# Prologue of a diffusion / mLSTM layer: the order in which SyncE loads token tiles and modulation weights

## The chip, the cores and the metric

One core of one Trainium2 chip. The metric is the device time of one execution in microseconds; a kernel's time is the median over its runs.

## The reference, cut to what matters

One layer over 1024 latent tokens and 128 context tokens, model width 1024, all in float32. The part that the change touches is the head of the layer:

```python
ada = jax.nn.silu(cond) @ p['w_ada'] + p['b_ada']      # (1, 1024) @ (1024, 6144)
sh1, sc1, g1, sh2, sc2, g2 = jnp.split(ada, 6, axis=-1)
h = modulate(layer_norm(x), sh1, sc1)                  # layer_norm(x) * (1 + sc1) + sh1
proj = h @ p['w_in']
```

`cond` is one vector for the latent tokens and another for the context tokens. Behind it come a pooling mixer, a bidirectional chunkwise mLSTM, an output projection, a gated convolutional feed-forward network and two post-norm residuals; the outputs are the tokens of both groups and the final mLSTM state.

## The kernel before, in words

Tokens stand in nine tiles of 128 (eight latent, one context), each 128 x 1024 float32, 512 KB. Every engine has a program written out by hand, with semaphores between them.

SyncE issues the loads (lines 361 to 420). First come seven small ones of vectors (`rowsv`). Then `load_ada1(i)` (line 374) loads block i of the first 2048 columns of `w_ada`, 1024 x 256 elements, 1024 KB, into a ring of six buffers; blocks 6 and 7 wait until TensorE is done with blocks 0 and 1 (`pe_ada`). `load_x0(t)` (line 380) loads token tile t; three semaphores go round over the nine tiles, so from tile 3 on SyncE first waits until tile t - 3 has landed. The two are interleaved by hand in lines 386 to 405, with the convolution taps (`rowsd`), the gate weights (`wgr`) and the gate bias between and behind them. After them SyncE issues four loads of projection weights (`raw`), the stabiliser row and the pooling factors (`invt`), and then waits at lines 421 and 422 until all nine tiles of `h1lo` are written.

TensorE (lines 657 to 677) runs eight blocks. In block i it first transposes the result row of block i - 1, which waits for ScalarE's copy (`arow_ready`), then, for i = 3, 5 and 7, the eight 128 x 128 blocks of a normalised token tile (0, 1 and 2; `x_transposes`), for i = 6 the taps, and then multiplies the two condition vectors with the eight row blocks of weight block i (line 646; 16 instructions in the trace). Behind block 7 come the last two transposes (`pe_adaT`), the transposes of token tiles 3 to 5, the first gate group (line 690, 24 products, which needs h1 of tiles 0 to 2 and `wglo`), the transposes of tiles 6 to 8, and the other gate groups.

ScalarE (lines 1057 to 1070) makes the SiLU of the condition vectors, and for each block copies the result row out of PSUM. Ahead of the copy of block 6 it also copies the taps (`dwc`), which waits for TensorE's transposes of them in block 6, and rounds the gate weights to `wghi` (line 1068). Then it modulates the first half of each transposed tile (`hm`, line 1079), rounds the tile to `h1hi` (line 1084) and, behind tile 4, prepares the first two units of projection weights (`whi`, line 1055).

VectorE (lines 1533 to 1561) works on the token tiles strictly in order. Its loop over t takes the statistics of tile t (lines 1536 to 1539, waiting for the load) and then normalises tile t - 1 in place (line 1543, waiting for POOL's `rstd`). Only behind the ninth normalisation does it wait for `pe_adaT`, add the bias (`adaT`, line 1555) and make 1 + scale (`ada1p`, line 1561). ScalarE's and its own modulation wait for that.

POOL computes `rstd` for each tile (line 1289). Between tiles 3 and 4 it waits for `wghi` and makes `wglo`:

```python
if t == 3:
    pool.wait_ge(wghi_ready, 1)
    sub_hi(wglo[:, :, :], wgr[:, :, :], wghi[:, :, :]).then_inc(wglo_ready, 1)
```

Later it makes `h1lo`, the part of each modulated tile that the rounding left over (line 1284).

Of the kernel before, what the change touches and what calls it, by code (L numbers as in the profile page):

```python
# [15 lines left out]
NT = T // P  # L32
# [32 lines left out]
ADA1_RING = 6  # L65
# [22 lines left out]
def layer(nc, x_prompt, x_sample, c, state_C, state_n, state_m, c_ctx, w_ada, b_ada, w_in, b_gates,  # L88
          w_qk_conv, hn_g, w_pool, pool_scale, w_out, ln1_g, ln1_b, w_up, w_dw, b_dw, w_down,
          ln2_g, ln2_b, inv_count, y_prompt, y_sample, new_C, new_n, new_m, scan_rows, gate_rows, pool_out, x1_rows):  # L90
    with ExitStack() as stack, nc.allow_non_contiguous_dma(reason="normaliser column of the state, stabiliser rows"):
# [193 lines left out]
        def x_rows(x_s, x_p, t):  # L285
            return x_s[0, t * P:(t + 1) * P, :] if t < LT else x_p[0, :, :]
# [75 lines left out]
        def _(sp):  # L362
# [11 lines left out]
            def load_ada1(i):  # L374
                if i >= ADA1_RING:
                    sp.wait_ge(pe_ada, i - ADA1_RING + 1)
                sp.dma_start(adaw1[:, i % ADA1_RING, :, :], ada_v[:, :, i * AC:(i + 1) * AC]
                             ).then_inc(ada1_in[i % ADA1_RING], 16)

            def load_x0(t):  # L380

                if t >= 3:
                    sp.wait_ge(x_in[t % 3], 16 * (t // 3))
                sp.dma_start(xt[:, t, :], x_rows(x_sample, x_prompt, t)).then_inc(x_in[t % 3], 16)

            load_ada1(0)
            load_ada1(1)
            load_x0(0)
            load_ada1(2)
            load_x0(1)  # L390
            load_ada1(3)
            load_x0(2)
            load_ada1(4)
            load_ada1(5)
            taps_v = w_dw[0].rearrange("a b (f e) -> (a b f) e", e=P)
            for j in range(2):
                sp.dma_start(rowsd[0:NTAP * FT // 2, j, :],
# [1 line left out]
            sp.dma_start(wgr[:, :, :], w_in[0, :, 5 * H * P:5 * H * P + NGATE].rearrange("(k p) n -> p k n", p=P)  # L399
                         ).then_inc(wg_in, 16)  # L400
            load_ada1(6)
            load_x0(3)
            load_ada1(7)
            for t in range(4, NT):
                load_x0(t)
            sp.dma_start(bgate[:, :], b_gates[0].partition_broadcast(P)).then_inc(bg_in, 16)

            proj_v = w_in[0].rearrange("(k p) n -> p k n", p=P)
# [192 lines left out]
            for g in range(NG):  # L601
# [4 lines left out]
                if g > 0:  # L606
                    for i in range(GT - 1):
                        store_y((g - 1) * GT + i)
                    for i in range(GT):
                        t = g * GT + i  # L610
# [15 lines left out]
        def _(pe):  # L626
# [94 lines left out]
            def misc_job(job):  # L721
# [11 lines left out]
                elif kind == "mcol":  # L733
                    pe.wait_ge(mrow_ready, 1)
                    mm(ps[:, 7, 0:1], mrow[0:1, :], one11[0:1, :], start=True, stop=True).then_inc(pe_mcol, 1)
                elif kind == "tok":
                    pe.wait_ge(exps_ready, 1)
                    for j, src in enumerate((Ac, Wr, enm)):
                        nc.tensor.transpose(ps[:, 7, j * P:(j + 1) * P], src[:, :], ident[:, :])
                    mm(ps[:, 7, 3 * P:4 * P], bc(gcol[:, 4:5], [P, P]), ident[:, :], start=True, stop=True).then_inc(pe_tok, 1)  # L740
                elif kind == "v":
                    _, h, part = job
                    pe.wait_ge(tok_ready, 1)
                    pe.wait_ge(tile_out, H + h + 1)
                    if jobs_done["v"]:
                        pe.wait_ge(v_ready, jobs_done["v"] + 1)
                    for ck in range(4 * part, min(4 * part + 4, NT)):
                        last = nc.tensor.transpose(ps[:, 7, (ck % 4) * P:(ck % 4 + 1) * P], qk[:, h, chunk(ck)], ident[:, :])
                    last.then_inc(pe_v, 1)
                    jobs_done["v"] += 1  # L750
                elif kind == "pool":
                    _, g, part = job
                    pe.wait_ge(v_ready, 13)
                    pe.wait_ge(wpl_in, 16)
                    pe.wait_ge(pool_y, g + 1)
                    if jobs_done["pool"]:
                        pe.wait_ge(po_ready, jobs_done["pool"])
                    mm(ps[:, 7, 0:GN], wpl[:, g, :], qk[:, H + g, grp(part)], start=True, stop=True).then_inc(pe_pool, 1)
                    jobs_done["pool"] += 1
# [1359 lines left out]
```

## Time and profile before

| | |
|---|---|
| median of 3 runs | 1645.95 us (1644.61 to 1651.24) |
| profiled execution, its span from first to last instruction | 1644.4 us |
| TensorE products busy | 1423.7 us (87%) |
| VectorE busy | 977.9 us (59%) |
| POOL busy | 664.0 us (40%) |
| ScalarE busy | 419.0 us (25%) |
| DMA | 154.86 MB, mean 94 GB/s |
| mean granted TensorE clock | 0.942 of full speed |

Of the profiled execution's own time the span is all that is given; it lies 1.5 us under the median of the runs. The engines' shares are averages over stages with different limits; the stage that is touched here is the first 80 us. The span starts with the first instruction, and all times below count from there.

### The profile page before, as it was taken

What the parts mean: (1) busy time and instruction counts of PE and PEld (TensorE: products, weight loads), DVE (VectorE), ACT (ScalarE), POOL (GpSimd) and SP (SyncE); (2) the same over time, 40 slices, a digit from 0 to 9 for tenths busy, and PEclk for the clock granted to TensorE, in tenths of its full rate; (3) what the DMA queues carried; (4) which work ended last, traced back from release to release, by engine and by line L of the source; (5) the groups of instructions that cost most, each with busy time, mean ns of one, the idle gap of its engine ahead of it and who ended that gap; (6) DMA issues with size and microseconds to landing.
All of it is one profiled execution on the core that took longest, in us unless ns stands there. A gap on an engine that the chain in (4) does not pass through costs nothing.

```text
span 1644.4 us, 20713 instructions
## 1 busy us (share of the span) xinstructions
PE 1423.7 (87%) x7423; PEld 1252.8 (76%) x7423; DVE 977.9 (59%) x1476; ACT 419.0 (25%) x663; POOL 664.0 (40%) x468
## 2 busy tenths in 40 slices
PE   7776589997986686756999999999999999998993
PEld 2576579886986555556999999999999877666762
DVE  2689977876688656775556566566565511512416
ACT  1520112342111323243111211211211233333331
POOL 1668930033343246642222222222222245675674
PEclk9797789998999799877999999999999999999997
DMA  9231133443324443331111111111111333335341
GB/s 310 57 97 58 58 99 101 140 151 94 93 78 167 109 147 124 98 111 48 43 45 38 45 39 44 45 38 45 38 45 41 136 117 121 104 114 176 112 169 73
DMA packets 158519, 154.86 MB, mean 94 GB/s; under 512 B 10920, under 2 KB 128772, under 8 KB 158212
## 3 DMA queue, kind: packets, MB, share of 16 engines
q1 hardware_dynamic: 158179, 149.48, 29.2%
q0 software_dynamic: 288, 4.72, 0.7%
q8 instruction: 29, 0.48, 0.1%
q14 instruction: 23, 0.18, 0.0%
HBM read 139.34 MB, written 14.83 MB: 94 GB/s over the span
## 4 chain that ended last, share of the span: by engine, by line
PE 62%; DVE 17%; POOL 8%; DMA 5%; ACT 4%; issue 3%; SPq 1%; ACTq 0%; DVEq 0%; POOLq 0%
PE ps L1005 33%; PE ps L1033 11%; PE ps L715 10%; DVE aacc L1712 4%; POOL wlo L1284 3%; PE ps L959 2%; DMA raw<-in_w_out 2%; DMA raw<-in_w_down 1%; DVE stats L1889 1%; ACT hm L1197 1%; DVE aacc L1710 1%; DVE wlo L1573 1%; ACT whi L1255 1%; PE ps L680 1%; PE ps L859 1%
## 5 line engine op out<-in xcount | busy, mean ns | idle before, releaser
L1284 POOL TENSOR_TENSOR wlo<-raw,whi 128x512 fp32r<-128x512 f32 x190 | 287.1, 1511 | 625.8 <-ACT whi L1228 411.5
L1005 PE MATMUL ps<-h2hi,whi 128*128 128x384 f32 x1032 | 346.8, 336 | 2.0 <-ACT gs L1233 2.0
L1005 PE MATMUL ps<-h2hi,wlo 128*128 128x384 f32 x1032 | 346.8, 336 | 0.0
L1005 PE MATMUL ps<-h2lo,whi 128*128 128x384 f32 x1032 | 346.8, 336 | 0.0
L2010 DVE SCALAR_TENSOR_TENSOR acc<-gs,taps,acc 128x945 f32<-128x945 f32 (+2 forms) x176 | 234.6, 1333 | 6.2
L1005 PEld LDWEIGHTS ps<-h2hi,whi 128*128 128x128 f32 x1032 | 194.0, 188 | 2.3 <-issue 2.3
L1005 PEld LDWEIGHTS ps<-h2lo,whi 128*128 128x128 f32 x1032 | 194.0, 188 | 0.0
L1005 PEld LDWEIGHTS ps<-h2hi,wlo 128*128 128x128 f32 x1032 | 194.0, 188 | 0.0
L2047 DVE TENSOR_TENSOR wlo<-raw,whi 128x512 fp32r<-128x512 f32 x65 | 54.9, 844 | 222.7 <-ACT whi L1255 222.6
L1033 PE MATMUL ps<-whi,ushi 128*128 128x512 f32 x396 | 164.9, 416 | 21.2 <-POOL wlo L1284 8.5
L715 PE MATMUL ps<-h1hi,whi 128*128 128x384 f32 x480 | 171.3, 357 | 0.0
L715 PE MATMUL ps<-h1lo,whi 128*128 128x384 f32 x480 | 163.7, 341 | 0.0
L715 PE MATMUL ps<-h1hi,wlo 128*128 128x384 f32 x480 | 163.5, 341 | 0.0
L1033 PE MATMUL ps<-whi,uslo 128*128 128x512 f32 x396 | 158.0, 399 | 0.0
L1033 PE MATMUL ps<-wlo,ushi 128*128 128x512 f32 x396 | 157.1, 397 | 0.0
L1228 ACT ACTIVATE whi<-raw 128x512 fp32r<-128x512 f32 x88 | 55.7, 633 | 391.0 <-PE ps L1005 383.8
L1712 DVE SCALAR_TENSOR_TENSOR aacc<-adaw,colv,aacc 128x256 f32<-128x256 f32 x224 | 142.9, 679 | 3.4
L1055 ACT ACTIVATE whi<-raw 128x512 fp32r<-128x512 f32 x90 | 56.2, 629 | 326.3 <-PE ps L715 224.5
L1255 ACT ACTIVATE whi<-raw 128x512 fp32r<-128x512 f32 x130 | 82.2, 632 | 202.8 <-PE ps L1033 191.4
L1033 PEld LDWEIGHTS ps<-whi,ushi 128*128 128x128 f32 x396 | 75.0, 189 | 64.6 <-POOL wlo L1284 32.5
L2004 DVE COPY taps<-dwc 128x9 f32 (+1 forms) x22 | 5.3, 242 | 183.2 <-ACT gs L1233 183.2
L1573 DVE TENSOR_TENSOR wlo<-raw,whi 128x512 fp32r<-128x512 f32 x53 | 62.7, 1184 | 83.9 <-ACT whi L1055 83.5
(243 smaller groups left out, 2260.9 us busy)
## 6 DMA issues: line engine op xcount, KB each, us to landing
raw<-in_w_down SPq DMA_DIRECT2D x132, 256.0 KB, 2.6
raw<-in_w_up SPq DMA_DIRECT2D x88, 256.0 KB, 2.9
adaw<-in_w_ada SPq DMA_DIRECT2D x32, 512.0 KB, 3.8
raw<-in_w_out SPq DMA_DIRECT2D x48, 256.0 KB, 4.1
raw<-in_w_in SPq DMA_DIRECT2D x40, 256.0 KB, 4.2
adaw<-in_w_ada SPq DMA_DIRECT2D x8, 1024.0 KB, 10.0
Dm<-scan_rows SPq DMA_DIRECT2D x18, 256.0 KB, 4.7
x_rows<-yt SPq DMA_DIRECT2D x9, 512.0 KB, 3.1
```

Source lines behind the costliest of these rows:

```text
L715: last = mm(ps[:, bank, 0:GN], a[:, n % 2, k * P:(k + 1) * P], b[:, kk, grp(g)], start=(kk == 0 and a is whi and b is h1hi), stop=(kk == K ...
L959: last = mm(ps[:, bank, :], a[:, k, chunk(g * GT + i)], b[:, n % 2, :], start=(k == 0 and a is mixhi and b is whi), stop=(k == KT - 1 and ...
L1005: last = mm(ps[:, 3 * (q // 2) + g, 0:GN], a[:, q % 2, k * P:(k + 1) * P], b[:, kk, grp(g)], start=(kk == 0 and a is whi and b is h2hi), s ...
L1033: last = mm(ps[:, bank, :], a[:, q // 2, i * P:(i + 1) * P], b[:, q % 2, :], start=(first and q < 2 and a is ushi and b is whi), stop=(fin ...
L1055: fn(whi[:, n % 2, :], raw[:, n % RAWN, :], ACT.Copy).then_inc(whi_ready, 1)
L1228: fn(whi[:, m % 2, :], raw[:, m % 4, :], ACT.Copy).then_inc(whi_ready, 1)
L1255: fn(whi[:, m % 2, :], raw[:, m % 4, :], ACT.Copy).then_inc(whi_ready, 1)
L1284: return nc.gpsimd.tensor_tensor(out, full, hi_part.bitcast(F32), ALU.subtract)
L1573: tt(wlo[:, n % 2, :], raw[:, n % RAWN, :], whi[:, n % 2, :].bitcast(F32), ALU.subtract).then_inc(wlo_dve, 1)
L1712: last = stt(aacc[:, w, :], adaw[:, n % 2, k, :], s_col, aacc[:, w, :], ALU.mult, ALU.add)
L2010: step(stt(lat3[1][:, ro, co], lat3[0][:, ri, ci], taps[:, tap:tap + 1], lat3[1][:, ro, co], ALU.mult, ALU.add), 3 + m)
L2047: tt(wlo[:, m % 2, :], raw[:, m % 4, :], whi[:, m % 2, :].bitcast(F32), ALU.subtract).then_inc(wlo_dve, 1)
```

## The change

SyncE issues the loads of all nine token tiles first, then weight blocks 0 to 5, then what stood behind them in the same order as before, with weight blocks 6 and 7 next to each other. The waits inside `load_x0` and `load_ada1` stay. Nothing else is changed (sixteen empty lines at the head of the file go, so line numbers fall by 16).

```diff
-            load_ada1(0)
-            load_ada1(1)
-            load_x0(0)
-            load_ada1(2)
-            load_x0(1)
-            load_ada1(3)
-            load_x0(2)
-            load_ada1(4)
-            load_ada1(5)
+            for t in range(NT):
+                load_x0(t)
+            for i in range(ADA1_RING):
+                load_ada1(i)
             taps_v = w_dw[0].rearrange("a b (f e) -> (a b f) e", e=P)
             for j in range(2):
                 sp.dma_start(rowsd[0:NTAP * FT // 2, j, :],
@@ -399,10 +378,7 @@
             sp.dma_start(wgr[:, :, :], w_in[0, :, 5 * H * P:5 * H * P + NGATE].rearrange("(k p) n -> p k n", p=P)
                          ).then_inc(wg_in, 16)
             load_ada1(6)
-            load_x0(3)
             load_ada1(7)
-            for t in range(4, NT):
-                load_x0(t)
             sp.dma_start(bgate[:, :], b_gates[0].partition_broadcast(P)).then_inc(bg_in, 16)
```

## Rows read from the trace of the kernel before

**Rows 1.** The page's head.

```profile
span 1644.4 us, 20713 instructions
```

**Rows 2.** Timeline of SyncE's queue, 0 to 120: start, us, queue, line, operation, count.

```profile
40.72 2.83 SPq L413 DMA_DIRECT2D raw<-in_w_in  x4
...
44.46 1.65 SPq L420 DMA_DIRECT2D invt<-in_inv_count  x1
80.16 0.37 SPq L423 DMA_DIRECT2D wpl<-in_w_pool  x1
```

**Rows 3.** Chain that ended last, 0 to 170: start, us, engine or DMA, line.

```profile
3.41 5.34 DMA adaw<-in_w_ada
...
28.17 10.43 DMA xt<-in_x_sample
38.62 1.30 DVE stats L1536 x2
...
62.34 6.57 PE ps L690 x24
```

**Rows 4.** Timeline of TensorE over the eight blocks; brackets: idle before, and releaser.

```profile
8.89 5.47 PE L646 MATMUL ps<-adaw,colv 128*2 128x256 f32 x16 [3.37 <-DMA adaw<-in_w_ada]
...
15.03 3.62 PE L646 MATMUL ps<-adaw,colv 128*2 128x256 f32 x16
...
19.32 3.62 PE L646 MATMUL ps<-adaw,colv 128*2 128x256 f32 x16
...
38.85 3.62 PE L646 MATMUL ps<-adaw,colv 128*2 128x256 f32 x16
...
48.24 0.28 PE L654 MATMUL ps<-ident,arow 2*128 2x2 f32 x2 [0.47 <-ACT arow L1070]
...
53.65 1.94 PE L639 MATMUL ps<-ident,xt 128*128 128x128 f32 x8 [5.14 <-ACT hm L1079]
```

**Rows 5.** The same timeline, VectorE and POOL, 39 to 52.

```profile
39.56 0.46 POOL L1284 TENSOR_TENSOR wglo<-wgr,wghi 128x128 fp32r<-128x128 f32 x1 [3.65 <-ACT wghi L1068]
...
40.42 1.05 POOL L1289 TENSOR_TENSOR rstd<-mv,neghalf 128x1 f32<-128x1 f32 x1 [0.40 <-DVE mv L1539]
...
42.61 0.80 DVE L1543 TENSOR_SCALAR xt<-xt,mv,rstd 128x1024 f32<-128x1024 f32 x1
...
44.96 0.80 DVE L1543 TENSOR_SCALAR xt<-xt,mv,rstd 128x1024 f32<-128x1024 f32 x1
...
50.89 0.81 DVE L1543 TENSOR_SCALAR xt<-xt,mv,rstd 128x1024 f32<-128x1024 f32 x1 [0.44 <-POOL rstd L1289]
51.62 0.18 DVE L1555 TENSOR_TENSOR adaT<-ps,colv 128x32 f32<-128x32 f32 x1
```

**Rows 6.** The DMA view, 36 to 39 us; packet counts are cumulative from the smallest.

```profile
DMA packets 340, 1.19 MB, mean 396 GB/s; under 512 B 39, under 2 KB 54, under 8 KB 340
```

**Rows 7.** Stretches: PE, PEld, DVE, ACT, POOL busy, then granted clock, DMA share, GB/s.

```profile
8.50:20.50 12.00, 10.69 (x42) 3.83 (x43) 4.02 (x9) 0.75 (x2) 1.60 (x2) 1.00 1.08 367
...
50.20:53.60 3.40, 0.00 (x0) 0.00 (x0) 2.89 (x9) 1.52 (x5) 0.66 (x1) 0.50 0.01 2
...
62.30:67.20 4.90, 4.86 (x16) 2.30 (x17) 3.75 (x9) 4.87 (x11) 4.61 (x2) 0.50 0.02 3
```

**Rows 8.** The tile view of the token tiles, 0 to 60: landing times and waits.

```profile
  DVE stats L1536: 28.5, 5
...
DMA to landing us min/median/max: 3.8/8.6/11.7
```

**Rows 9.** The DMA view, 30 to 46: transfers by line, size, us to landing.

```profile
xt<-in_x_prompt SPq DMA_DIRECT2D x1, 512.0 KB, 5.3
```

**Rows 10.** The same timeline, first gate group and ScalarE beside and behind it.

```profile
62.62 0.53 PE L690 MATMUL ps<-h1lo,wghi 128*16 128x384 f32 x1
62.94 0.53 PE L690 MATMUL ps<-h1hi,wglo 128*16 128x384 f32 x1
...
64.79 1.13 ACT L1055 ACTIVATE whi<-raw 128x512 fp32r<-128x512 f32 x2
...
69.82 1.50 ACT L1079 ACTIVATE hm<-ps,adaT,ada1p 128x128 f32<-128x128 f32 x4 [1.40 <-PE ps L639]
```

## The prediction

> **What bounds the kernel now.** I read the page's head first: a span of 1644.4 us [rows 1]. Only the first 80 us concern this change, because SyncE's queue is the only thing that it touches, and that queue stands still from about 46 until 80.16, when the last tile of h1lo is written (line 422) [rows 2]. Whatever the prologue loses or gains up to there is handed on whole to all that follows. I then read the chain of waits over the prologue [rows 3]. It begins with the landing of the first modulation weights, goes through TensorE's first blocks, crosses to a load of a token tile that ends at 38.6, and from there runs through VectorE's normalisation into the modulation. So two streams nearly meet there, and both have to be timed.
>
> TensorE's stream: eight blocks of 16 products start with the first weights at 8.89 and end with the last two transposes at 48.24 + 0.28 = 48.52 [rows 4], 39.6 us. A plain block takes 4.29 us from start to start (15.03 to 19.32), of which 3.62 are products; the transposes of a token tile come on top in three of them. Only the first block waits for a DMA.
>
> VectorE's stream: nine rounds of statistics and normalisation; at full pace one takes 2.35 us (42.61 to 44.96). The last normalisation starts at 50.89, and only behind it comes adaT at 51.62 [rows 5]. TensorE had been ready 3.1 us earlier: VectorE sets the end.
>
> **The change, part by part.** It adds and removes no transfer: nine token tiles of 512 KB and eight weight blocks of 1024 KB, issued by SyncE before and after. Only their order changes, with everything behind them in SyncE's queue.
>
> *The first weights land later.* They now stand behind nine tiles, 9 x 524,288 B = 4.72 MB. The rate for such tiles: from 36 to 39 us 286 of the 340 packets are larger than 2 KB, which only the tiles have, and 396 GB/s were moved [rows 6]. That gives 11.9 us. The stretch from 8.5 to 20.5, mostly weights, shows 367 [rows 7]; at that rate it would be 12.9, and as far above 396 as that lies below, 425, it would be 11.1. I take 11.9, the row with the same transfers. The Trainium skill (DMA: Bandwidth & Descriptors, section Where 436 GB/s comes from) says that a load from HBM is bound at about 358 GB/s for one core. By that figure the tiles would take 13.2 us, and the sum below would be 11.7 us instead of 10.4; the measured 396 speaks against it.
>
> *Three tiles in flight.* Each tile from the fourth on is issued only when the one three before it has landed (line 383), and the weights stand behind that. Three tiles are 4.0 us of data. If an issue takes 3.8 us to land, the shortest for a tile in the trace [rows 8], the transfers hide the wait and it costs nothing. If it takes 5.3, as the last tile did with the projection weights beside it [rows 9], the ninth tile ends after two such rounds and three tiles of data: 2 x 5.3 + 4.0 = 14.6 us, 2.7 more. I take zero, since the tiles now have the queue to themselves; 2.7 goes into the range.
>
> *TensorE's stream moves as a block.* First block at 8.89 + 11.9 = 20.8. Weights then land every 2.9 us (1.05 MB at 367 GB/s [rows 7]), under the block's 4.29, so no later block waits. Blocks 6 and 7 reuse buffers: SyncE waits for the first and second block's end, 14.36 + 11.9 = 26.3 and 30.5, and needs the data at 38.85 + 11.9 = 50.8 and later [rows 4]: nothing. The end of the stream: 48.52 + 11.9 = 60.4.
>
> *VectorE's waits go, and POOL's takes their place.* Before, VectorE sat 28.5 us waiting for tiles [rows 8]. Now all nine have landed by about 17 to 18 us. But it can't run through them. POOL computes the reciprocal deviation, and after that of tile 3 it waits for ScalarE's wghi, which ScalarE makes in its step for block 6 (lines 1062 to 1068, 1290 to 1292). Before, that wait ended at 39.56, just ahead of VectorE's need at 40.42 [rows 5]. Now it moves with TensorE's stream, to 51.5. Queued behind it on POOL: the reciprocals of tiles 4 to 8; on VectorE: the normalisation of tile 4 and with it every later round and adaT. The wglo subtraction ends at 40.02 + 11.9; the reciprocal of tile 4 takes 1.05, so the normalisation of tile 4 starts at 41.1 + 11.9 = 53.0. From there the rounds are what they were: 42.61 to 51.62, 9.0 us, mostly busy. adaT at 62.0, still behind TensorE's 60.4. The shift of adaT is 62.0 - 51.6 = 10.4 us: of the 11.9 only 1.5 is given back, not the 3.1 that VectorE was late by.
>
> *What follows adaT.* The h1 stage up to 80 us uses nothing that a DMA brings late: the projection weights were issued by 43.6 us [rows 2], the same bytes stand ahead of them now, and ScalarE first uses them at 64.8 [rows 10]. If that cover of 20 us went, ScalarE would wait in tile 4. The stage moves by 10.4.
>
> *The clock.* The first 16 products took 5.47 us, every later 16 3.62 [rows 4]: the first were slow, and the engine sped up on the way. The later start could catch more or less of this: between 3.62 (-1.9 us) and twice that, 7.2 (+1.8), as the two levels are 1.2 and 2.4 GHz. The first gate group ran its 24 products in 6.57 us [rows 3], at the low level (granted 0.50) for the first 4.9 [rows 7]. At the low level throughout it would be 24 x 0.32 = 7.7 (+1.1), 0.32 being the step from product to product there; at the high level 3.8, of which only 1.4 can be gained, ScalarE's idle time behind it [rows 10]. I take zero for both, as what goes before each is nearly the same.
>
> Sum: +11.9 - 1.5 = **+10.4 us**. Against the profiled execution: 1644.4 + 10.4 = 1654.8. The median of the runs is 1.5 above that span, so 1645.95 + 10.4 = **1656.4**.
>
> **The rivals.**
>
> *TensorE alone sets the end* (chance 0.07). If POOL's wait is off the path, only 3.1 comes back: 11.9 - 3.1 = +8.8, 1654.8. For it: TensorE's end is only 1.6 us before VectorE's by my reckoning. Against it: the order on POOL is fixed by the code.
>
> *Three in flight throttle the tiles* (0.15): +10.4 + 2.7 = +13.1, 1659.1. For it: the tile that VectorE saw at 38.62 had been issued at 28.17 or a little after [rows 3], so landings can come late even at full rate.
>
> *The clock stays up* (0.15). TensorE's idle time ahead of the h1 transposes shrinks from 5.1 us (48.52 to 53.65 [rows 4]) to 3.6. If the granted clock then never falls ahead of the gate group, 1.4 comes back: +9.0, 1655.0. The Trainium skill (TensorE: Matmul & The Clock Gate, Part 1) ties the clock to how busy the engine has recently been, which is the rule this rival would go by. Against it: before, the clock was already at 0.50 from 50.2 [rows 7], only 1.7 us into the idle stretch.
>
> *The late start is hidden* (0.05), the side on which it is not slower. Place: the six blocks from the first to the one that releases POOL. They took 8.89 to 38.85, 30.0 us, 5.0 each with transposes and the round trip through ScalarE. If TensorE could work them off as fast as weights land, every 2.9 us, 12.6 us would come back: 10.4 - 12.6 = -2.2, 1643.8. It decides where a block takes 3.3 us or less (30.0 - 10.4 = 19.6, by six) for no loss at all, and 4.6 or less for one inside what can be measured. Against it: 3.62 of each block is products, and the wait for ScalarE between blocks stays in the program.
>
> My forecast has 0.58.
>
> **How the numbers follow.** The unknown costs move the sum from 10.4 - 0.8 (tile rate) - 1.9 - 1.4 = +6.3 to 10.4 + 2.7 + 1.8 + 1.1 = +16.0; not all come together. The range, 1651.5 to 1662, takes in nearly all of it. A measurement of this kernel can tell about 0.5%, 8.2 us, from no change. The forecast's lower tail (0.09 of its 0.58), half of the first and third rival and most of the last lie inside that: same 0.23. Faster 0.02, out of the last rival's lower end. Slower 0.75.
>
> **What the changed profile would show.** The first product on adaw at 20.8 (20 to 23.5); a stretch of tile loads at 390 to 410 GB/s with no gaps; no wait of a later block for a DMA; POOL's wglo at about 51.5 and VectorE idle ahead of the normalisation of tile 4 with POOL's reciprocal as the releaser; adaT at 62.0 and the last h1lo near 90. I am wrong if the first product comes before 19 us (a queue that doesn't serve in order), if adaT follows the last TensorE transpose directly, or if the stretch behind 90 us differs in length from before.

## The result and the profile after

The changed kernel takes 1659.32 us (median of 6 runs, 1656.9 to 1663.43), the kernel before beside it 1647.39: a ratio of 1.0073, 95% interval 1.005 to 1.0096, or 12.0 us. Its profiled execution has a span of 1661.7 us and took 1663.4; that of before had 1644.4, so the two profiles lie 17.3 us apart, 5 more than the medians. Where those 5 come from is a question of its own, answered below as far as it can be.

The chain of waits of the kernel after, 0 to 180 us (start, duration, what), against [rows 3]:

```profile
4.29 5.93 DMA xt<-in_x_sample
10.23 4.76 DMA xt<-in_x_sample
15.38 8.16 DMA adaw<-in_w_ada
23.68 5.13 PE ps L622 x16
...
54.01 0.45 POOL wglo L1260
54.46 0.52 POOL rstd L1265
55.00 0.81 DVE xt L1519
...
62.21 1.06 POOL rstd L1265
```

Tile 2 is issued at 4.29 and has landed at 10.2; only then can SyncE issue tile 5, which lands at 15.0, and only then tile 8 and, at 15.38, the first weights. They land at 23.54 (15.38 + 8.16), where they were there at 8.75. From there the chain goes through TensorE's blocks and ScalarE's wghi to 54.0. The last part is POOL's: wglo, the reciprocal of tile 4, the normalisation of tile 4, and on to the last tile. A token tile's load no longer stands in front of VectorE's rounds.

The timeline of the same stretch, against [rows 4] and [rows 5] (the same instructions, with line numbers lower by 24, since 16 empty lines and 8 others are gone ahead of them):

```profile
23.68 5.12 PE L622 MATMUL ps<-adaw,colv 128*2 128x256 f32 x16 [18.30 <-DMA adaw<-in_w_ada]
...
29.47 3.62 PE L622 MATMUL ps<-adaw,colv 128*2 128x256 f32 x16
...
53.29 3.62 PE L622 MATMUL ps<-adaw,colv 128*2 128x256 f32 x16
...
54.01 0.45 POOL L1260 TENSOR_TENSOR wglo<-wgr,wghi 128x128 fp32r<-128x128 f32 x1 [38.11 <-ACT wghi L1044]
54.41 1.43 POOL L1265 TENSOR_TENSOR rstd<-mv,neghalf 128x1 f32<-128x1 f32 x2
55.00 0.81 DVE L1519 TENSOR_SCALAR xt<-xt,mv,rstd 128x1024 f32<-128x1024 f32 x1 [35.54 <-POOL rstd L1265]
...
62.68 0.28 PE L630 MATMUL ps<-ident,arow 2*128 2x2 f32 x2 [0.47 <-ACT arow L1046]
63.29 0.81 DVE L1519 TENSOR_SCALAR xt<-xt,mv,rstd 128x1024 f32<-128x1024 f32 x1 [0.44 <-POOL rstd L1265]
64.02 0.18 DVE L1531 TENSOR_TENSOR adaT<-ps,colv 128x32 f32<-128x32 f32 x1
```

The bracket of 55.00 is the line to read: VectorE stood idle for 35.5 us, though its last tile had landed by 20.2 (issued at 15.01, 5.2 us to landing), and POOL released it. TensorE's stream ended at 62.96, adaT came 1.1 us behind it. So most of adaT's delay is TensorE's own: without POOL's wait adaT could have come 1.1 us sooner, not more. The tile view of the token tiles says the same in sums, against [rows 8]:

```profile
  POOL rstd L1265: 36.0, 2
  DMA xt<-in_x_sample: 5.6, 1
...
DMA to landing us min/median/max: 3.3/4.8/5.9
```

SyncE's restart, its first load behind the h1 stage (in which the nine tiles are modulated and rounded), comes at 91.75, against 80.16 [rows 2]: 11.6 us.

```profile
91.75 0.37 SPq L399 DMA_DIRECT2D wpl<-in_w_pool  x1
```

### The profile page after: what moved, and what is told of

Its sections match the earlier page's. It is cut to its first block, busy times and chain, and to the rows that moved or that the text cites. A ratio compares the mean times of both kernels' runs of the same rounds, so it can differ in the third digit from the quotient of the medians.

```text
span 1661.7 us, 20713 instructions
## 1 busy us (share of the span) xinstructions
PE 1423.9 (86%) x7423; PEld 1254.1 (75%) x7423; DVE 979.4 (59%) x1476; ACT 418.8 (25%) x663; POOL 660.5 (40%) x468
## 4 chain that ended last, share of the span: by engine, by line
PE 62%; DVE 18%; POOL 7%; DMA 5%; ACT 4%; issue 3%; SPq 1%; ACTq 0%; DVEq 0%; POOLq 0%
PE ps L981 32%; PE ps L1009 11%; PE ps L691 9%; DVE aacc L1688 5%; POOL wlo L1260 3%; PE ps L935 2%; DMA raw<-in_w_out 2%; PE ps L622 1%; DMA raw<-in_w_down 1%; DVE stats L1865 1%; ACT hm L1173 1%; DVE wlo L1549 1%; DVE aacc L1686 1%; PE ps L835 1%; PE ps L851 1%
## 5 line engine op out<-in xcount | busy, mean ns | idle before, releaser
L2023 DVE TENSOR_TENSOR wlo<-raw,whi 128x512 fp32r<-128x512 f32 x65 | 54.9, 845 | 222.1 <-ACT whi L1231 222.0
L1009 PE MATMUL ps<-whi,ushi 128*128 128x512 f32 x396 | 165.1, 417 | 20.8 <-POOL wlo L1260 8.4
L1688 DVE SCALAR_TENSOR_TENSOR aacc<-adaw,colv,aacc 128x256 f32<-128x256 f32 x224 | 154.1, 729 | 3.4
L1549 DVE TENSOR_TENSOR wlo<-raw,whi 128x512 fp32r<-128x512 f32 x53 | 58.8, 1111 | 88.4 <-ACT whi L1031 88.2
```

The lines of the kernel that those rows point to most:

```text
L1009: last = mm(ps[:, bank, :], a[:, q // 2, i * P:(i + 1) * P], b[:, q % 2, :], start=(first and q < 2 and a is ushi and b is whi), stop=(fin ...
L1549: tt(wlo[:, n % 2, :], raw[:, n % RAWN, :], whi[:, n % 2, :].bitcast(F32), ALU.subtract).then_inc(wlo_dve, 1)
L1688: last = stt(aacc[:, w, :], adaw[:, n % 2, k, :], s_col, aacc[:, w, :], ALU.mult, ALU.add)
L2023: tt(wlo[:, m % 2, :], raw[:, m % 4, :], whi[:, m % 2, :].bitcast(F32), ALU.subtract).then_inc(wlo_dve, 1)
```

## The experiments

Each is an edit of the changed kernel unless it says otherwise. The table has, from each profile, the start of the first product on adaw, adaT, SyncE's restart, and the stretch from there to the first scan load (the first load of `Dm`, line 459 before, 435 after); then the ratio to the kernel before with its interval.

| kernel | first product | adaT | restart | stretch | ratio |
|---|---|---|---|---|---|
| before | 8.89 | 51.62 | 80.16 | 306.6 | |
| after | 23.68 | 64.02 | 91.75 | 311.9 | 1.0073 (1.005 to 1.0096) |
| e1_again | 24.32 | 64.58 | 92.27 | 308.9 | 1.0079 (1.0051 to 1.0107) |
| e12_after_third | 23.76 | 64.03 | 91.76 | 308.9 | 1.0067 (1.0043 to 1.0092) |
| e2_no_tile_wait | 21.41 | 61.60 | 89.26 | 308.8 | 1.0061 (1.0038 to 1.0084) |
| e3_wglo_late | 23.87 | 63.49 | 91.87 | 305.9 | 1.0072 (1.0051 to 1.0093) |
| e5_three_first | 13.42 | 55.00 | 83.33 | 306.5 | 1.0091 (1.0067 to 1.0115) |
| e9_three_again | 12.95 | 53.16 | 80.85 | 311.9 | 1.002 (0.9996 to 1.0045) |
| e6_six_first | 20.02 | 60.87 | 88.84 | 309.1 | 1.0065 (1.0048 to 1.0083) |
| e8_before_late | 8.76 | 51.79 | 80.25 | 306.3 | 1.0006 (0.9993 to 1.0018) |
| e10_before_again | 8.69 | 51.62 | 80.20 | 306.3 | 1.0003 (0.9981 to 1.0025) |
| e7_even_only | 8.81 | 50.08 | 78.24 | 309.2 | 1.0004 (0.9992 to 1.0016) |
| e4_even_late | 8.75 | 48.60 | 77.05 | 306.0 | 0.9983 (0.9969 to 0.9997) |
| e11_even_late_again | 8.86 | 48.79 | 77.30 | 306.1 | 0.997 (0.9954 to 0.9985) |

### Do three tiles in flight throttle the loads?

```diff
-                if t >= 3:
-                    sp.wait_ge(x_in[t % 3], 16 * (t // 3))
-                sp.dma_start(xt[:, t, :], x_rows(x_sample, x_prompt, t)).then_inc(x_in[t % 3], 16)
+                sp.dma_start(xt[:, t, :], x_rows(x_sample, x_prompt, t)).then_inc(x_in[t // 3], 16)
...
-                norm_stats(xt[:, t, :], t % 4, t, var_ready, x_in[t % 3], 16 * (t // 3 + 1))
+                norm_stats(xt[:, t, :], t % 4, t, var_ready, x_in[t // 3], 48)
```

> The changed kernel, with SyncE no longer waiting for tile t - 3 before it issues tile t; the tiles share a semaphore by threes, and VectorE waits for all three of a group. Theory A (three in flight throttle): the tiles then load at 396 GB/s without gaps, the first product on adaw comes at 20.8 instead of 23.7, SyncE's restart behind the h1 stage moves from 91.8 to 88.9, and the kernel gains 2.9 us against the changed one. Theory B (the mean rate of such loads at the start of the program is lower, or the queue's order delays the weights whatever the waits): the first product stays at 23 or later, and nothing is gained.

The first product came at 21.41, where the three profiles of the changed kernel have 23.68 to 24.32 (2.3 to 2.9 us), and the restart at 89.26 against 91.75 to 92.27 (2.5 to 3.0 us). The times, 1.0061 against 1.0067 to 1.0079, point the same way but can't tell it. The DMA view of 9 to 16 us shows it directly; first the kernel after:

```profile
GB/s 398 398 351 445 398 375 258 351 281 328 304 421 421 328 328 234 164 117 281 257 374 421 328 398 258 211 375 234 211 258 234 234 234 258 351 374 328 328 351 351
DMA packets 603, 2.20 MB, mean 314 GB/s; under 512 B 67, under 2 KB 67, under 8 KB 603
```

and then the kernel without the wait:

```profile
GB/s 374 375 257 281 398 421 375 398 398 351 398 421 445 445 445 421 398 398 398 398 445 468 445 398 398 398 398 398 445 468 445 421 398 398 375 398 445 445 398 492
DMA packets 779, 2.85 MB, mean 407 GB/s; under 512 B 84, under 2 KB 84, under 8 KB 779
```

Apart from the smallest packets (67 and 84), only 4 KB rows move in both, and those are token tiles; weights have rows of 1 KB. With the wait the rate falls in holes to 117 GB/s and averages 314; without it 407. Theory A holds, with most of its size: 21.41 instead of the 20.8 it gave. The Trainium skill (DMA: Bandwidth & Descriptors, section Where 436 GB/s comes from) puts the bound of an HBM load at about 358 GB/s, one core's half of its stack; 407 over 7 us on one core lies above it, so here the measurement decides.

### Does POOL's wait hold VectorE?

```diff
             for t in range(NT):
...
-                if t == 3:
-                    pool.wait_ge(wghi_ready, 1)
-                    sub_hi(wglo[:, :, :], wgr[:, :, :], wghi[:, :, :]).then_inc(wglo_ready, 1)
+            pool.wait_ge(wghi_ready, 1)
+            sub_hi(wglo[:, :, :], wgr[:, :, :], wghi[:, :, :]).then_inc(wglo_ready, 1)
```

> The changed kernel, with POOL's wait for wghi and its wglo moved behind the ninth reciprocal. Theory (POOL's wait holds VectorE): VectorE finishes all nine tiles by about 30 us and adaT follows TensorE's last transpose directly, near 63.0 where the changed kernel had 64.0; SyncE's restart at 90.7 to 90.8 instead of 91.8. Rival (POOL's wait is beside the path): adaT stays at 64.0. With 1 us out of 1659 the times can't tell the two apart, the profile can.

The timeline of VectorE in that kernel:

```profile
27.89 0.81 DVE L1518 TENSOR_SCALAR xt<-xt,mv,rstd 128x1024 f32<-128x1024 f32 x1 [0.44 <-POOL rstd L1265]
63.49 0.19 DVE L1530 TENSOR_TENSOR adaT<-ps,colv 128x32 f32<-128x32 f32 x1 [34.79 <-PE ps L630]
```

VectorE was through at 28.7 and then waited for TensorE alone (the bracket), whose stream ended at 63.46 in this execution: adaT followed within 0.1 us, where it had been 1.1 behind. That part of the theory holds. The restart didn't move as expected (91.87, not 90.8): TensorE's stream came half a microsecond later, and the h1 stage took 28.4 us from adaT to the restart instead of 27.7. So the gain of this edit is seen at adaT only, 0.5 us against the first profile of the changed kernel, and not at the restart. Over all fourteen profiles the stage takes 27.7 to 28.6, and it follows how long the products of the first gate group keep their slow step of 0.32 us: 3.0 to 3.2 us in the five profiles with 27.7, 3.7 in the one with 28.0, 4.1 to 5.0 in those with 28.2 to 28.6. The granted clock there was 0.50, that is 1.2 GHz: for 4.9 us of the group before [rows 7], for about 3.1 us after, as two stretches of the changed kernel show (last three numbers: granted clock, DMA share, GB/s):

```profile
65.00:75.00 10.00, 6.09 (x25) 4.84 (x26) 5.14 (x16) 9.80 (x20) 7.34 (x4) 0.50 0.00 1
74.70:77.80 3.10, 3.07 (x10) 1.42 (x11) 1.96 (x6) 3.07 (x7) 2.82 (x2) 0.50 0.00 0
```

The same edit in the kernel before, where VectorE should be bound by a tile's landing and not by POOL:

> The kernel before with POOL's wglo behind the ninth reciprocal, the order of the loads untouched. Theory (in the kernel before, VectorE is bound by tile 4's landing at 38.6, not by POOL): adaT stays at 51.6 and SyncE's restart at 80.2, within 0.3. Rival (POOL's wait costs there too): adaT up to 1 us earlier. The stretch from SyncE's restart to the first scan load is one more sample of how it varies: 304 to 312.

adaT at 51.79, restart at 80.25, ratio 1.0006: nothing. POOL's wait costs only once the change has moved it.

### Is it the number of tiles ahead?

```diff
-            for t in range(NT):
+            for t in range(3):
                 load_x0(t)
...
             load_ada1(7)
+            for t in range(3, NT):
+                load_x0(t)
```

and the same with 6 for 3.

> The changed kernel with only tiles 0 to 2 ahead of the weight blocks, tiles 3 to 8 behind block 7. No tile ahead of the weights has to wait for another. Theory (the loss is the weights' place in the queue, 1.32 us per tile ahead): first product on adaw at 8.9 + 4.0 = 12.9; POOL's wglo ends at 44.0, adaT comes at 53.6, SyncE restarts near 82.1, 2 us more than before. Rival (any reordering of the start costs the whole amount, for example by keeping TensorE idle and slow): first product and SyncE's restart near those of the changed kernel, 23.7 and 91.8.

> The changed kernel with tiles 0 to 5 ahead of the weight blocks, tiles 6 to 8 behind block 7. Tiles 3 to 5 wait for 0 to 2. Theory (1.32 us per tile, plus about 1.4 for each round of three that waits): first product at 8.9 + 7.9 + 1.4 = 18.2, adaT at 58.9, SyncE's restart near 86.9. Rival (the wait between tiles costs nothing in the first round, only in the second): first product at 16.8, adaT 57.5, restart 85.5.

With three, the first product came at 13.42, 4.5 us later than before, for 4.0 expected; adaT was 3.4 late and the restart 3.2, for 2 expected. The first 16 products ran slow for longer (6.35 us, not 5.47), which made up 0.9 of the 3.4. The rival, a fixed price, falls. With six, 20.02: later than the 18.2 of the theory and the 16.8 of its rival. So the price rises with the number (4.1 to 4.5, 11.1, 14.8 to 15.4 us), but not evenly: the second three cost some 3 us beyond their 4.0 us of data, the third three nothing. Both theories of that run missed. The chains of waits show where the unevenness lies: the first weights are issued at 4.75 with three tiles ahead, at 10.66 with six and at 15.1 to 15.4 with nine, so the first round of waiting costs 5.9 us and the second 4.4 to 4.7; from issue to landing the first block then takes 8.1 to 8.5, 9.2, and 8.2 to 8.9 us. Why the first round is the longer stays open.

The four runs of three-first had a median 12.0 us above before, though its profile was only 3.2 us late at the restart. A second measurement:

> The kernel with three tiles first, once more. Its profile had SyncE's restart at 83.3, 3.2 us behind the kernel before, while its three timed runs were 1656.4, 1665.1 and 1658.8, 12 above. Theory (executions differ by several us behind the prologue, and three runs were too few): the restart is near 83.3 again and the median comes out at 1.002 times before, 1648 to 1651. Rival (this order costs something that only some executions show): the median stays 1.007 or more above before, and the profile, if it catches it, shows a gap outside the first 83 us.

The ratio is 1.002 (12 runs from 1647.8 to 1663.9), as the theory had it; the first 1.0091 rested on four runs, one of them of 1665.1 us, and its interval, drawn from so few, didn't cover that. But the restart, expected at 83.3 again, came at 80.85. The 2.5 us between two executions of one program are TensorE's: the first product 0.5 us earlier, the first 16 in 4.99 us instead of 6.35, and 0.6 in the h1 stage, where the gate group was slow for 3.1 us instead of 4.4. So a single profile can't tell an effect of 1 us at the restart.

### Where the two profiles' other 5 us came from

> The changed kernel as it is, profiled once more. Its first profile shows two parts: +11.6 us at SyncE's restart behind the h1 stage (80.2 before, 91.8 after) and another +5.4 us that appears between there and the first scan load (386.7 before, 403.7 after), while the median of the runs moved by only 12. Theory: the second part is not of the change, VectorE's aacc products and POOL's pooling meet in another phase from execution to execution. Then the stretch from SyncE's restart to the first scan load, 306.6 before and 311.9 after, comes out different from 311.9 here, anywhere from 304 to 312, and the median stays near 1.007 times before. Rival: the change itself shifts VectorE against POOL in a fixed way; then the stretch is 311.9 again within 0.5, and the median should move by 17, not 12. Both theories: first product on adaw near 23.7, adaT near 64.0.

> The changed kernel, a third profile and more runs. Expected: first product between 23.5 and 24.5, restart between 91.5 and 92.5, ratio 1.006 to 1.009, and a stretch from restart to the first scan load between 305 and 312.

> The kernel before, timed against itself, as a null. Expected ratio 1.000 within 0.002. The stretch from SyncE's restart to the first scan load as one more sample, 304 to 312, SyncE's restart at 80.2 within 0.3.

The stretch from restart to the first scan load is 311.9 in one profile of the changed kernel and 308.9 in the two others, so the rival, a fixed shift of this stretch, falls. It takes one of three lengths over all fourteen profiles: about 306, 309 or 312. The same program shows two of them (306.5 and 311.9 with three tiles first). VectorE's products on aacc (the condition vectors times the later columns of w_ada, summed up there) carry part of it. Groups of VectorE between restart and first scan load, in the kernel before:

```profile
L1712 DVE SCALAR_TENSOR_TENSOR aacc<-adaw,colv,aacc 128x256 f32<-128x256 f32 x224 | 142.9, 679 | 3.4
```

and after:

```profile
L1688 DVE SCALAR_TENSOR_TENSOR aacc<-adaw,colv,aacc 128x256 f32<-128x256 f32 x224 | 154.1, 729 | 3.4
```

The same 224 instructions, 11 us longer (busy, mean ns); the 32 TENSOR_SCALAR products on the same tile were 8 us shorter (28.4 to 20.4), so the stall had moved between them and 3.2 us are left, of the 5.3 by which the stretch is longer. The second profile of three-first (311.9) has the same sums as the kernel after. The other ten profiles, those of 309 us among them, have

```profile
L1688 DVE SCALAR_TENSOR_TENSOR aacc<-adaw,colv,aacc 128x256 f32<-128x256 f32 x224 | 144.6, 686 | 3.4
```

(this one is of e1_again) and 27.1 to 27.2 us for the other 32, with 306 as well as with 309 us of stretch: the step from 306 to 309 is not in these products. All three profiles with the loads as before have about 306, the three of the changed kernel 309 or 312, but the changed kernel with wglo late has 305.9: that the change makes the longer ones likelier is neither shown nor excluded. The medians argue for little: they moved by 11.9 to 12.2, the restart by 11.6 to 12.1.

Nor does this stretch alone make up the 5 us. The three profiled executions of the changed kernel span 1661.7, 1661.8 and 1661.9 us, and those with the loads as before 1644.4, 1643.2 and 1643.3. In the two with 309 us the part behind the first scan load is longer instead (1260.6 and 1261.3 us, against 1258.0 in the first). All three lie 3.6 to 4.7 us above the median of their own measurement. With wglo late, at almost the same restart (91.87), the profiled execution spans only 1653.7. So the rest behind the prologue varies by some 8 us between kernels that are alike up to there, and what sets it is open.

The kernel before, measured against itself, came out at 1.0003 (0.9981 to 1.0025).

### An order that beats both

```diff
-            for t in range(NT):
-                load_x0(t)
-            for i in range(ADA1_RING):
-                load_ada1(i)
+            load_ada1(0)
+            for i in range(1, ADA1_RING):
+                load_ada1(i)
+                load_x0(i - 1)
...
+            load_x0(5)
             load_ada1(6)
+            load_x0(6)
+            load_x0(7)
             load_ada1(7)
+            load_x0(8)
```

once with POOL's edit of above, once without.

> A version meant to beat both: weight block 0 and then blocks 1 to 5 each followed by one token tile, tile 5, block 6, tiles 6 and 7, block 7, tile 8, and POOL's wglo behind the ninth reciprocal. Theory: TensorE starts at 8.9 as before, ends its eight blocks at 48.5 as before, and VectorE is through with all tiles by about 46, so adaT comes at 48.6 instead of 51.6, and SyncE restarts at 77.1 instead of 80.2: 3 us less than before, 14 to 15 less than the changed kernel. Rival (weight blocks now land too late for TensorE, as a tile stands between any two): a product waits for a DMA, and TensorE's end moves behind 48.5 by as much.

> The even order of the fourth kernel, with POOL's wglo left between tiles 3 and 4. Theory (POOL's wait is a bound of its own, tied to block 6): wglo stays at 39.6, the normalisation of tile 4 starts near 40.6 and adaT comes at 49.6 to 50.1, between the 51.6 of before and the 48.6 with wglo late; SyncE restarts near 78.3. Rival (the order alone gives everything): adaT at 48.6 and restart at 77.1.

> The even order with POOL's wglo late, once more, since its gain is small. Theory: 0.998 again, adaT at 48.6, restart at 77.1. Rival (its gain was chance, the kernel is no faster): ratio 1.000 or above.

The order alone brings adaT to 50.08 and no measurable time (1.0004): POOL's wglo starts at 40.06 in its timeline, and the normalisation of tile 4 waits for what stands behind it:

```profile
40.06 0.45 POOL L1264 TENSOR_TENSOR wglo<-wgr,wghi 128x128 fp32r<-128x128 f32 x1 [11.35 <-ACT wghi L1048]
41.06 0.81 DVE L1523 TENSOR_SCALAR xt<-xt,mv,rstd 128x1024 f32<-128x1024 f32 x1 [6.44 <-POOL rstd L1269]
```

With wglo late adaT is at 48.60 and 48.79, the restart at 77.05 and 77.30, and both measurements have the kernel faster, 0.9983 (0.9969 to 0.9997) and 0.997 (0.9954 to 0.9985), some 3 to 5 us. That is little beside the interval of the kernel before against itself, but both lie below 1 and the restart is 2.9 and 3.1 us sooner. The rival of late weight blocks falls: in neither did a product behind the first block wait for a DMA. The timeline of the second:

```profile
46.63 0.45 POOL L1264 TENSOR_TENSOR wglo<-wgr,wghi 128x128 fp32r<-128x128 f32 x1
46.69 0.94 DVE L1522 TENSOR_SCALAR xt<-xt,mv,rstd 128x1024 f32<-128x1024 f32 x1 [0.44 <-POOL rstd L1269]
...
48.48 0.28 PE L634 MATMUL ps<-ident,arow 2*128 2x2 f32 x2 [0.46 <-ACT arow L1050]
48.79 0.19 DVE L1534 TENSOR_TENSOR adaT<-ps,colv 128x32 f32<-128x32 f32 x1 [1.16 <-PE ps L634]
```

VectorE is done at 47.6 (about 46 had been expected), 1.2 us before TensorE, and waits for it: TensorE's stream is now the bound.

## Why the prediction was right or wrong

It gave +10.4 us, and 12.0 (8.2 to 15.8 by the interval) were measured: slower, and mainly by the mechanism it named, later weights, but one step of it failed. By its own steps:

*The first weights land later.* Right in kind, short in size: +14.8 us (15.4 and 14.9 in the other profiles), not 11.9. The rate of 396 GB/s was no mistake, tiles load at 407 when nothing holds them.

*Three tiles in flight.* This is the step that failed. It was taken at zero, on the argument that 3.8 us from issue to landing would hide behind 4.0 us of data. The chain of the kernel after shows two rounds of 5.9 and 4.8 us. 3.8 was the shortest landing of the trace, that of a tile with little ahead of it in the queue; where three are issued together the third also waits for those ahead of it. Taking the wait away gave 2.3 to 2.9 us at the first product; the 0.6 by which it was still behind 20.8 no run explains. The last tile had landed by 20.2, not 17 to 18. The rival *Three in flight throttle the tiles* had the right case and nearly the right price: 14.6 us for the shift, 14.8 measured, and 1659.1 us for the kernel. It had deserved more than 0.15.

*TensorE's stream moves as a block.* Right: no later block waited for a DMA. Its 16 first products were 0.35 us shorter, by the clock.

*POOL's wait takes the place of VectorE's.* Right in its links, from the releaser to the 9.0 us that follow (55.00 to 64.02); moving the wait took VectorE off the path, and adaT came directly behind TensorE. Of the shift 2.4 us came back where 1.5 were forecast: the 0.35 of the clock, and the reciprocal of tile 4, which took 0.52 and not 1.05. *TensorE alone sets the end* thereby fell, by 1.1 us.

*What follows adaT* and *the clock*. The stage moved as one, except that its gate group left the low clock sooner: 27.7 us from adaT to the restart against 28.5, 0.8 given back where zero was taken and up to 1.4 allowed. *The clock stays up* fell: it was at 0.50 from 65 to 77.8.

*The late start is hidden* fell; the blocks kept their 4.29 us.

Sum of what was measured: 14.8 - 2.4 - 0.8 = 11.6. The forecast was closer in its total than in its terms, since the missing 2.9 and the unforeseen 1.7 partly cancel; that is luck. Against the profiled execution it gave 1654.8, and the span was 1661.7.

Of its signs, two told of the failed step: the first product at 23.68 was just outside 20 to 23.5, and the tile loads at 390 to 410 GB/s without gaps were not there. A third, that it would be wrong if the stretch behind 90 us differed in length, came true by 5.4 us. It was not a good one: with three tiles first, that stretch differs by 5.4 us between two executions of one program.

## What to carry to other kernels

In a queue that is served in order, whatever is put ahead pushes the rest back by its full transfer time, so put loads in the order in which consumers run out of work; here one tile between two weight blocks, TensorE's 4.29 us per block hiding both. When a load is moved earlier for one engine, follow that engine's other waits: VectorE got its last tile 25 us sooner (20.2 against 45.2) and stood 35.5 us for POOL, whose program order ties it to the stream that was delayed. What that wait costs is only what it adds behind the stream, 1.1 us here. A limit on transfers in flight has to be weighed with the landing time of a full set, not with the shortest in the trace.

## What the runs showed of the hardware that was not expected

Loads of 4 KB rows ran at 407 GB/s over 7 us on one core, mixed weights and tiles at 367 [rows 7]. And 224 identical VectorE instructions took 142.9, 144.6 or 154.1 us in all, and the stretch they lie in 306, 309 or 312 us over fourteen profiles; which one an execution takes was not found out.
